# Transformer block pair on one core: order and engines of the opening norm, and a Sqrt placed ahead of the final norm

### Which function is being tuned?

```python
def rms_norm(x, g, eps=1e-6):
    y = x * lax.rsqrt(jnp.mean(x * x, axis=-1, keepdims=True) + eps)
    return y * g

h = rms_norm(x, g_mix)          # x is 256 x 2048
proj = h @ w_in                 # first product of the kernel
...
return rms_norm(x, final_g)     # last step of the kernel
```

### Which lines change?

Ahead of the first product: SyncE waits for the last quarter of x before it issues the first weight units. ScalarE issues the vectors first, squares x four tiles at a time, and issues the constants after the last square and the two further inputs after the root. VectorE adds the first two tiles of each four to the last two, so TensorE sums 8 tiles in place of 16. The ones come from a memset, and TensorE's wait for the constants stands behind its first three weight units. At the end, a Sqrt on a value that nothing needs is placed ahead of ScalarE's last squares.

```diff
@@ semaphores and areas @@
-        s_vprep = sem("vectors_prepared")
+        s_vprep, s_pairs, s_ones = sem("vectors_prepared"), sem("squares_paired"), sem("ones_set")
...
+        ONES, QUADS = KT_[:, 0:P], (SQ[:, :, :], MBK[:, :, :, :, :].rearrange("p h tt a n -> p (h tt a n)").rearrange("p (a t) -> p a t", t=T))
+        PAIRS = [a[:, :, :].rearrange("p n a -> p (n a)").rearrange("p (a t) -> p a t", t=T) for a in (MAB, DA)]
@@ sync @@
             for q in range(4):
                 sp.dma_start(XT[:, 4 * q:4 * q + 4, :], A["xT"][:, 4 * q:4 * q + 4, :]).then_inc(s_x[q], 16)
+            sp.wait_ge(s_x[3], 16)
             for s in range(RING):
                 sp.dma_start(ring[:, s, :], A["weights"][s]).then_inc(slot_full[s], 16)
@@ tensor @@
-            pe.wait_ge(s_con, 16)
-
-            for k in range(KT):
-                pe.wait_ge(s_sq, k + 1)
-                pe.matmul(PX[:, 0, 0:T], con("ones"), SQ[:, k % 4, :], start=(k == 0),
-                          stop=(k == KT - 1)).then_inc(s_squsd, 1)
+            pe.wait_ge(s_ones, 1)
+            for n in range(8):
+                pe.wait_ge(s_pairs, n // 2 + 1)
+                mm = pe.matmul(PX[:, 0, 0:T], ONES, PAIRS[n // 2 % 2][:, n % 2, :], start=(n == 0), stop=(n == 7))
+                if n % 2:
+                    mm.then_inc(s_squsd, 1)
             for u in range(3):
                 unit(u, u, HT, first=0 if u == 0 else None)
+            pe.wait_ge(s_con, 16)
@@ scalar @@
+            act.dma_start(V[:, :], A["vectors"]).then_inc(s_vec, 16)
+
+            for q in range(4):
+                act.wait_ge(s_x[q], 16)
+                if q >= 2:
+                    act.wait_ge(s_pairs, q - 1)
+                act.activation(QUADS[q % 2], XT[:, 4 * q:4 * q + 4, :], ACT.Square).then_inc(s_sq, 1)
             act.dma_start(C[:, :], A["constants"]).then_inc(s_con, 16)
-            act.dma_start(V[:, :], A["vectors"]).then_inc(s_vec, 16)
+            act.wait_ge(s_ms, 1)
+            act.activation(RS[:, :], RS[:, :], ACT.Sqrt).then_inc(s_rt, 1)
             act.dma_start(LORA, A["lora"]).then_inc(s_lora, 16)
             act.dma_start(GUP, A["gate_up"]).then_inc(s_lora, 16)
-
-            for k in range(KT):
-                act.wait_ge(s_x[k // 4], 16)
-                if k >= 4:
-                    act.wait_ge(s_squsd, k - 3)
-                act.activation(SQ[:, k % 4, :], XT[:, k, :], ACT.Square).then_inc(s_sq, 1)
-            act.wait_ge(s_ms, 1)
-            act.activation(RS[:, :], RS[:, :], ACT.Sqrt).then_inc(s_rt, 1)
...
             block_of_hidden(3, last=True)
+            act.activation(MS[:, 0, 0:1], MS[:, 0, 0:1], ACT.Sqrt, scale=0.0)
             squares(3, 3)
             root(3)
@@ vector @@
+            dve.memset(ONES, 1.0).then_inc(s_ones, 1)
             dve.memset(MBF[:, :, 0:1], 0.0)
...
             def first_norm():
-                dve.wait_ge(s_squsd, KT)
+                for q in range(4):
+                    dve.wait_ge(s_sq, q + 1)
+                    if q >= 2:
+                        dve.wait_ge(s_squsd, q - 1)
+                    dve.tensor_tensor(PAIRS[q % 2], QUADS[q % 2][:, 0:2, :], QUADS[q % 2][:, 2:4, :],
+                                      ALU.add).then_inc(s_pairs, 1)
+                dve.wait_ge(s_squsd, 4)
                 dve.tensor_scalar(RS[:, :], PX[:, 0, 0:T], 1.0 / D, 1e-6, ALU.mult, ALU.add).then_inc(s_ms, 1)
```

### What did one profiled run look like?

One profiled execution on the slowest core, in us unless ns is written; L12 is line 12 of the kernel. 1 busy time (PEld: TensorE's weight loads), 2 busy tenths in 40 slices (PEclk: granted clock), 3 DMA queues, 4 the chain that ended last, 5 costly groups with the idle time before them and its releaser, 6 DMA issues.

```text
span 3334.9 us, 46443 instructions
## 1 busy us (share of the span) xinstructions
PE 3209.6 (96%) x18906; PEld 2770.9 (83%) x18906; DVE 1851.9 (56%) x2387; ACT 1392.3 (42%) x1954; POOL 211.3 (6%) x263
## 2 busy tenths in 40 slices
PE   8999999998999999999998899999999999999998
PEld 7777777766787878877897779999998989889896
DVE  2333333366577777767656883444565555545454
ACT  2222222244455656656541013675434434434343
POOL 0000000020000000000137630000000000000000
PEclk9999999998999999999998998999999999999999
DMA  6222222222267778878553333445555555545454
GB/s 230 89 76 76 89 76 85 81 76 76 104 228 296 296 282 321 318 265 317 211 185 119 126 114 121 165 165 177 215 190 178 201 189 188 187 169 189 174 184 148
DMA packets 81786, 581.72 MB, mean 174 GB/s; under 512 B 9009, under 2 KB 9265, under 8 KB 12338
## 3 DMA queue, kind: packets, MB, share of 16 engines
q1 hardware_dynamic: 78912, 566.27, 46.8%
q10 hardware_dynamic: 2674, 12.54, 1.0%
HBM read 574.58 MB, written 4.19 MB: 174 GB/s over the span
## 4 chain that ended last, share of the span: by engine, by line
PE 82%; DVE 10%; DMA 2%; ACT 2%; POOL 2%; issue 2%; ACTq 0%; SPq 0%; DVEq 0%; POOLq 0%
PE PG L717 10%; PE PG L658 8%; PE PG L656 8%; PE PG L659 8%; PE PG L683 5%; PE PG L684 5%; PE PG L682 5%; PE PG L1026 4%; PE PG L1027 4%; PE PG L1028 4%; PE PX L787 3%; DMA ring<-weights 2%; DVE work L2212 2%; PE PG L627 1%; PE PX L1067 1%
## 5 line engine op out<-in xcount | busy, mean ns | idle before, releaser
L547 DVE TENSOR_TENSOR ring_r<-ring,work_r 128x1024 fp32r<-128x1024 f32 x532 | 630.6, 1227 | 383.0 <-ACT work_r L540 376.8
L540 ACT ACTIVATE work_r<-ring 128x1024 fp32r<-128x1024 f32 x532 | 534.5, 1053 | 560.3 <-PE PG L659 234.7
L717 PE MATMUL PG<-HT,ring 128*128 128x256 f32 x1728 | 435.2, 389 | 0.0
L547 DVE TENSOR_TENSOR ring_r<-ring,C_r 128x1024 fp32r<-128x1024 f32 x244 | 289.3, 1227 | 222.8 <-ACT C_r L540 219.5
L540 ACT ACTIVATE C_r<-ring 128x1024 fp32r<-128x1024 f32 x244 | 245.0, 1052 | 389.8 <-PE PG L659 267.0
L659 PE MATMUL PG<-work_r,ring_r 128*128 128x256 f32 x1344 | 377.3, 281 | 7.1 <-issue 7.1
L659 PE MATMUL PG<-YT_r,ring_r 128*128 128x256 f32 x1280 | 361.2, 282 | 0.0
L717 PEld LDWEIGHTS PG<-HT,ring 128*128 128x128 f32 x1728 | 311.3, 190 | 55.4 <-issue 10.6
L659 PEld LDWEIGHTS PG<-work_r,ring_r 128*128 128x128 f32 x1344 | 255.7, 190 | 7.5 <-issue 7.5
L683 PE MATMUL PG<-ring_r,HT_r 128*128 128x512 f32 x640 | 252.4, 394 | 0.0
L659 PEld LDWEIGHTS PG<-YT_r,ring_r 128*128 128x128 f32 x1280 | 244.7, 191 | 0.0
(11 more groups left out here) (535 smaller groups left out, 6383.4 us busy)
## 6 DMA issues: line engine op xcount, KB each, us to landing
ring<-weights SPq DMA_DIRECT2D x536, 1024.0 KB, 4.8
XT<-xT SPq DMA_DIRECT2D x4, 512.0 KB, 11.1
XT<-x ACTq DMA_DIRECT2D x1, 2048.0 KB, 9.5
residual<-XT ACTq DMA_DIRECT2D x4, 512.0 KB, 3.2
XT<-residual ACTq DMA_DIRECT2D x1, 2048.0 KB, 11.6
result<-YT SPq DMA_DIRECT2D x8, 256.0 KB, 4.1
C<-constants ACTq DMA_DIRECT2D x1, 1608.0 KB, 9.0
work<-gate_up ACTq DMA_DIRECT2D x1, 1024.0 KB, 15.8
```

The costliest lines, as they stand in the source:

```text
L540: act.activation(w_high(u)[:, c], ring[:, u % RING, c], ACT.Copy).then_inc(w_hi, 1)
L547: dve.tensor_tensor(ring_r[:, u % RING, c], ring[:, u % RING, c], w_high(u)[:, c].bitcast(F32), ALU.subtract).then_inc(w_lo, 1)
L717: mm = pe.matmul(PG[:, u % BANKS, 0:T], ring[:, u % RING, k * P:k * P + P], HT[:, k, :], start=(k == 0), stop=(k == KT - 1))
```

### How fast was the old version?

| what | value |
|---|---|
| time, median of 3 | 3329.53 us (3325.53 to 3336.50) |
| the profiled execution | 3336.69 us, span 3334.9 us |
| TensorE busy | 3209.6 us, 96% of the span |
| VectorE busy | 1851.9 us, 56% |
| ScalarE busy | 1392.3 us, 42% |
| DMA, mean | 174 GB/s |
| chain that ended last, TensorE's share | 82% |

### Faster or slower?

New time over old: 0.9972, so close to no change.

| what | before | changed |
|---|---|---|
| time, median | 3330.70 us (14 runs, 3324.41 to 3337.61) | 3322.61 us (14 runs, 3315.87 to 3326.23) |
| ratio | | 0.9972, 95% interval 0.9964 to 0.9979 |
| the profiled execution | 3336.69 us, span 3334.9 us | 3326.23 us, span 3324.4 us |

The kernel is 0.28% faster, 9.3 us by the ratio (1 - 0.9972 times 3330.7; 7.0 to 12.0 us by its interval) and 8.1 us by the medians. The two profiled spans differ by 10.5 us, but single executions of one kernel lie up to 13 us apart, so a span alone proves little; what a stage costs is read inside it.

The account below looks back on a forecast made before the run. TensorE, busy nearly to the end, was taken as the bound, so only its first weight unit's start (7.5 to 8.2 us earlier) and the end (0.55 us) count: 8 to 8.75 us in all, giving 3321 us, range 3316 to 3327.

Parts of the forecast that it names:

- The opening bounds the start of the first weight unit, and x is late for sharing the DMA engines: Opening: normed tiles hang on x's last quarter, delayed by constants, further inputs and four weight units; unit starts 7.5 to 8.2 us earlier.
- The last quarter lands near 8.7 us: Opening: with x and the vectors (2.28 MB) alone in front, x's last quarter arrives 8.7 us earlier.
- Two sums stay behind: Opening, after the last addition of squares (about 0.64 us): two sums take 1.0 to 1.7 us, replacing a 1.15 us tail.
- The first weights should land by about 14 us: Opening: the first weights, issued at 8.8 us behind x, land by about 14 us, before the unit starts at 15.1 to 15.8.
- The end, where the table load moves off the path, 0.55 us: End: without the 1.28 us table load ahead of it, the root moves from 3324.76 to 3324.2 us, when the mean is ready.
- Everything between should move along unchanged: All stages between opening and end keep their length, so the whole gain is 8 to 8.75 us, about 0.25%.

### Why was the prediction right in its number, and where a step failed?

The prediction was 3321 us, range 3316 to 3327, with a gain of 8 to 8.75 us from opening and end. The time is 3322.61 us, 9.3 us less by the ratio. The number held by luck, because two misses offset each other: opening and end gave 5.9 us by the trace, and a stage that was to move along unchanged gave the rest. The main cause of the outcome thus has two parts of like size: the first weight unit starts 5.6 us earlier, because x comes ahead of ScalarE's inputs and a shorter sum follows it, and TensorE's program stands 31 instructions earlier, which shortens its stops in the last loop. With the change's shift of TensorE's program undone and all else kept, the kernel took 3326.84 us, 0.9988 of the kernel before (0.9979 to 0.9997): opening and end are worth about 4.0 us. With the opening's DMA order undone and the shift kept it took 3325.76 us, 0.9983 (0.9974 to 0.9993): shift and end are worth about 5.7 us.

**The opening bounds the start of the first weight unit, and x is late for sharing the DMA engines: right for the changed kernel, but x was not the only limit before.** The last squares start at 9.43 us in place of 17.39. In the kernel before, the chain that ended last ran through the constants and TensorE's sum (start us, us, what), and the last squares held the sum up by no more than 0.42 us (TensorE's weight loads):

```profile
0.74 8.99 DMA C<-constants
9.73 0.04 issue
9.77 8.06 PE PX L707 x24
17.83 0.02 issue
17.86 2.01 PE PX L707 x8
...
17.86 1.59 PEld L707 LDWEIGHTS PX<-SQ,C 128*128 128x128 f32 x8 [0.42 <-ACT SQ L1271]
```

By this reading an earlier x alone would have won little there, and it took the sum of 8 products that needs no constants as well; no run brought x in early and kept the old sum. What x shared with was not, however, the four weight units that the prediction named along with constants and further inputs. With ScalarE's four issues put back ahead of the squares the last quarter came at 17.32 us, though the weights still waited for x, and the first weight unit started at 23.66 us, no earlier than before; without SyncE's wait, the weights behind x on the same queue, it came at 9.52 us. So the order on ScalarE's queue brought x in early, and the added wait did not. The Trainium skill, page "DMA: Bandwidth & Descriptors", section "Queues, rings and completion order", says that descriptors of one issuing engine's row are consumed in ring order and that a DMA engine takes turns between rows; both runs agree (9.52 us with the weights behind x on one queue, 17.32 us with ScalarE's inputs on the other).

**"The last quarter lands near 8.7 us", read from the rates before: 0.7 us short.** It landed at 9.40 us.

**"Two sums stay behind" the last addition of squares, "1.0 to 1.7 us": the step of the opening that failed.** The prediction took the sum to keep up with the additions. TensorE needs 0.83 us for each of the eight products (6.62 us in all), so they queue: the last addition waits 1.01 us for a buffer that the sum must free, and the sum ends 2.07 us behind that addition's end (14.16 less 12.09). From the last squares' start to the unit's it took 8.25 us (9.43 to 17.68) where 6.4 to 7.1 was forecast.

**"The first weights should land by about 14 us": they landed at 17.64 us.** SyncE's added wait for x holds their issue until 9.42 us, and 1.6 MB of constants is issued at 9.43 us. This cost little, by estimate 0.16 us: the first tile starts at 16.89 us, and in the kernel before the first product followed that start by 0.63 us (22.66 to 23.29), which would be 17.52 us. Together the opening gave 5.6 us in place of 7.5 to 8.2.

**The end, where the table load moves off the path, 0.55 us: right.** The root moved up by 0.56 us against the row ahead of it. The Trainium skill, page "ScalarE activation tables: per-element evaluation and per-set limits", section "What a function is on this engine", puts functions of two different sets one table load of 1283 ns apart; the trace has 1.28 us. The load was only partly on the path, as forecast, because the mean takes 0.7 us beside it.

**"Everything between should move along unchanged": failed, in the kernel's favour.** TensorE goes back to the head of the last loop twice, and stands still at the jump and once more behind it. Before, it ran 11 products in between and stood still for 3.5 us; with 31 instructions fewer ahead of the loop it runs 26 and stands still for 1.6 to 1.9 us, and the clock recovers sooner or does not fall. A pass took 186.33 us before and 183.51 us changed. With 31 idle instructions (waits that are long met) added ahead of the changed kernel's products the pass took 186.29 us and the stops were 3.2 and 4.0 us; with 72 the second stop was gone, the pass took 179.41 us and the kernel 3314.76 us (0.9953). That the place alone can do this is shown by the kernel before with 41 idle instructions and nothing of the change: no second stop and 3320.81 us, 0.9964 (0.9950 to 0.9977), a gain as large as the whole change's. The Trainium skill, page "Runtime: NRT & Kernel Launch", section "Instruction fetch mechanics", says that each engine's program is refilled in 16 KiB blocks of 256 instructions, ahead of need only in sequence, and that a taken branch breaks this. The instruction queue's 156 packets for 2.56 MB are 16.4 KB each, which agrees, and so do their times: in each of the 27 stops of the eight traces one of them lands 1.2 to 1.9 us before the stop ends. That the missing program is what holds TensorE is inferred from this and from the stop following the loop's place in three shifts; no row names it as what ended a stop.

What stays open: the parts by the trace, 5.9 us and 2.8 and 3.8 us for the two passes, make 12.5 us, and the ratio gives 9.3 (7.0 to 12.0). A pass also differs where the stops do not, 181.23 and 179.41 us in two kernels without a second stop. The stages between differ from one execution to the next: in the profiled pair the lead of 5.3 us behind the first unit was 2.6 us when the loop came near (2640.00 against 2637.43 us), and in the profile with 31 idle instructions the same row came at 2629.99 us, a lead of 10.0. No run tells whether the change moves anything there.

### What carries over to other kernels?

In this kernel, 31 to 72 instructions more or fewer ahead of the last loop moved its head and with it the stop at each pass. So where a program has such a loop, pad it back to its old place and measure again before a gain of some tenths of a per cent is put down to the change. Look for idle time of TensorE behind loop heads that the profile calls "issue" (no wait that it shows), and place the head with idle instructions on purpose: here that alone won 12 us, as much as the whole change. To bring x in first it took keeping the inputs of the other queue, ScalarE's, back; for the weights, standing behind x on x's own queue was enough.

### What did the runs show of the hardware that was not expected?

TensorE's first products run at half pace although the rows give a granted clock of 1.00. TensorE in stretches of the kernel before, in which a product is two counts:

```profile
11.00:13.00 2.00, 2.00 (x6) 1.00 1.06 428
13.00:15.00 2.00, 2.00 (x6) 1.00 1.02 420
15.00:17.00 2.00, 2.00 (x10) 1.00 1.02 420
```

Six counts in 2 us become ten, without a change in the clock's column. In the changed kernel the eight sums are nearly over before the pace rises (6 counts from 11 to 13 us, the last of the 16 at 13.8): of 16 products, 8 were taken away, and the time of the sum fell only from 10.1 us, the wait for the last squares included, to 6.6.

The clock can fall behind the first stop alone: with the opening's DMA order undone, the first pass back had no second stop but a granted clock of 0.83 over its first 10 us, and took 183.08 us, nearly as long as with the stop (183.51). At half the clock the 26 products lasted 4.9 us, and the next packet of the program landed 3.7 us behind their start.
